# Turning blocks through the tensor engine in the rounded fp32 type

## The chip, the cores and the metric

One of the eight cores of one Trainium2 chip runs the whole program. A core has a tensor engine (PE, with the weight loads PEld beside it), a vector engine (DVE), a scalar engine (ScalarE, ACT in the profile), GpSimd (POOL) and a queue that issues transfers (SyncE, SP), each with an instruction stream of its own, and 16 DMA engines. The metric is device time in microseconds.

## The reference, cut to what matters

Two layers run over two groups of requests: one prompt of 512 tokens, and eight sequences of 16 new tokens with 256 cached ones. Layer a is stick-breaking attention, layer b differential attention over keys and values computed once between the layers.

```python
h = _rmsnorm(x, ln_pre) * (1.0 + scale) + shift
q, k, v, g = split(h @ w_in)                      # layer b: q, g; its k, v from w_kv_b
# layer a
log_stay = where(mask, log_sigmoid(-z), 0.0)
later = cumsum(log_stay, axis=3, reverse=True) - log_stay
a = where(mask, exp(log_sigmoid(z) + later), 0.0); o = a @ v
# layer b
p = softmax(where(mask, s, MASK_VALUE)); w = p[:, :, 0] - lam * p[:, :, 1]; o = w @ v
x = x + gate * _rmsnorm((o * silu(g)) @ w_out, ln_post)
```

All inputs and outputs are fp32. The model's width is 1024, with 16 heads of 64 in layer a and 8 heads of 2 x 64 in layer b.

## The kernel before

The 640 tokens are five tiles of 128: tiles 0 to 3 are the prompt, tile 4 holds the samples. `project` (L1993 on) multiplies the activations by a weight in chunks of 512 columns. Activation and weight are each split into a high and a low part of the rounded fp32 type, `F32R`, and every product is three matmuls, L1909 to L1911 (`parts`). The chunks run one after another: six for layer a's q, k and v (0 to 5), two for its output (6, 7), four for the shared keys and values and two for layer b's q (8 to 13), two for its output (14, 15). The gate columns are projected inside the attention loops (`gate`, 320 token columns a matmul).

Products in attention (`scores_a`, `values_a`, `scores_s`, `values_b` and others) take full fp32 operands. So do the transposes. `tp` is the tensor engine's transpose: the block of 128 x 128 is loaded as the stationary operand, the identity `ident` (part of `const`) streams through, and the turned block lands in a PSUM bank, from which ScalarE or DVE copies it. Six lines call it:

- L1985 in `turn`: 40 blocks of the normalised input (opening, groups of 4 or 2 blocks; the prompt's groups and the samples' alternate in the order `OPENING`), 48 of q and k in layer a's projections, 40 of the input between the layers, 40 of the shared keys and 4 of q in layer b's projections, 4 more of q at the end of layer b's attention, 40 of layer b's heads (`og`) before the last projection;
- L2115 in `turn_a`: 20 blocks of weights for each of the 8 pairs of heads in layer a;
- L2265 in `turn_b`: 10 blocks for each of the 8 heads of layer b;
- L2162 in `turn_k`: 16 blocks of cached keys for each of the 8 sequences, in both layers, through three banks in turn;
- L2192 in `turn_o` and L2205 in `sample_a`: 2 and 6 blocks for each sequence in layer a.

Around the attention of layer a, DVE scans (L1622) and multiplies (L1630) what ScalarE's sigmoids (L1041, L1042) made of PE's scores; PE turns the product and ScalarE copies it (L1049). For the samples SyncE loads each sequence's keys and values, 1 MB each, into two buffers as they come free (L646, L655). The order of the work on each engine is written out by hand, and every engine waits on counted semaphores.

The last projection ends in five row ends on DVE (`y_end`, L1367 to L1379: scale by the gate, normalise, add to x), behind DVE's last weight split `w_low` (L1347). The stores of y wait for them. x itself had been put away in DRAM and is loaded again ahead of that.

At the start DVE clears two small buffers (semaphore `s_cz`); PE waits for the conditioning vector and the constants and starts with the modulation weights (`first_mod`, L1945).

Of the kernel before, what the change touches and what calls it, by code (L numbers as in the profile page):

```python
# [28 lines left out]
P = 128  # L29
# [73 lines left out]
def build(nc, i, o):  # L103
    ctx = ExitStack()
    with ctx:
# [7 lines left out]
        with nc.sbuf_tensor("arena_rounded", [P, 40 * KB], F32R) as rounded:  # L113
            pass
        arena = sb("arena", [P, 141 * KB])
# [7 lines left out]
        X, RA, RB, RC, RD, KN = (region(20) for _ in range(6))  # L123
        X_r, RA_r = (rounded[:, 20 * KB * n:20 * KB * (n + 1)] for n in range(2))
# [24 lines left out]
        modT = sb("modT", [P, 6, KT, ROWS])  # L149
        const = sb("const", [P, C_N])  # L150
# [1109 lines left out]
        def _(dve):  # L1260
# [12 lines left out]
            nc.vector.memset(epsilon[:, :], EPS).then_inc(s_cz, 1)  # L1273

# [194 lines left out]
            def read(ci):  # L1469
                kind, c = chunks[ci][0], chunks[ci][2]  # L1470
                if kind[0] == "y":
                    for pos, t in enumerate(tiles(ci)):
# [423 lines left out]
        def _(pe):  # L1896
            for s in (a_z, a_t, a_av, c_kt, c_z, c_t, c_av, c_ot, b_s, b_t, b_o, d_kt, d_s, d_wt, d_o, *s_g):
                pe.sem_inc(s, HEAD)
            mm, tp = nc.tensor.matmul, nc.tensor.transpose
# [63 lines left out]
            def turn(stage, idx):  # L1963
# [8 lines left out]
                for b in range(PIECES[k][1] - PIECES[k][0] if kind == "q" else 4):  # L1972
# [15 lines left out]
            tr_src = {"xa": xh, "qa": qnat, "ka": knat, "xb": xh2, "kb": kbn, "q1b": qbn, "q2b": qbn, "og": obuf}  # L1988
# [4 lines left out]
            def project(ci, name):  # L1993
# [76 lines left out]
            pe.wait_ge(s_silu_c, 1)  # L2070
            pe.wait_ge(s_const, 16)
# [38 lines left out]
            def turn_a(p, u):  # L2110
# [3 lines left out]
                for j in range(q + 1):  # L2114
                    last = tp(ps[4 + u % 2][:, P * j:P * (j + 1)], beta[:, u % 4, P * j:P * (j + 1)], ident)  # L2115
# [35 lines left out]
            def turn_k(kcs, order_of, bank, done, k_in, pieces, ready, s, gates_read=None):  # L2151
                pe.wait_ge(k_in[s % 2], 16 * pieces * (s // 2 + 1))
                for c in range(4):
# [5 lines left out]
                    for a in range(2):  # L2159
                        j = 2 * c + a  # L2160
                        for k in range(PK):
                            last = tp(bank(("k", s, c))[:, PAST * a + P * k:PAST * a + P * (k + 1)],  # L2162
                                      kcs[s % 2][:, k, j // 4, P * (j % 4):P * (j % 4 + 1)], ident)
# [23 lines left out]
            def turn_o(s, b):  # L2187
# [3 lines left out]
                for g in range(2):  # L2191
                    last = tp(bank_a(("o", s, 0))[:, P * g:P * (g + 1)], so[:, b, P * g:P * (g + 1)], ident)  # L2192
                last.then_inc(c_ot, 1)

            def sample_a(s, b, more, first=False):
                if more:
                    turn_k(kc, turned, bank_a, read_a, c_k, PK, c_kt, s + 1)
                if not first:
                    turn_o(s - 1, 1 - b)
                for g in range(2):  # L2200
                    pe.wait_ge(c_mul, s * 2 + (HEAD + g + 1))
                    pe.wait_ge(c_at, s * 2 + (HEAD + g - 1))
                    for k in range(3):
                        w = P if k < 2 else NEW
                        last = tp(ps[4 + g][0:w, P * k:P * (k + 1)], sbeta[:, g, P * k:P * k + w], ident)  # L2205
# [18 lines left out]
            turn_k(kc, turned, bank_a, read_a, c_k, PK, c_kt, 0, gates_read=s_gr[0])  # L2224
# [36 lines left out]
            def turn_b(p, u):  # L2261
                pe.wait_ge(b_w, p * NT + (HEAD + u + 1))
                pe.wait_ge(b_wt, p * NT + (HEAD + u - 1))
                for j in range(NT - u):
                    last = tp(ps[4 + u % 2][:, P * j:P * (j + 1)], pr[:, u % 2, 0, P * j:P * (j + 1)], ident)  # L2265
# [120 lines left out]
```

## Time and profile before

| | us |
|---|---|
| median of 3 runs | 876.71 |
| lowest and highest | 876.52, 877.09 |
| the profiled execution | 875.48 |
| its span, first to last instruction | 873.7 |
| PE busy | 841.2 |
| DVE busy | 483.3 |
| ScalarE busy | 400.8 |

Busy time is the union of an engine's instructions. A matmul's duration holds its way through the array, and neighbours overlap; what one costs the engine is the distance from its start to the next start. A row of the timeline with "x4" is four neighbours merged, from the first start to the last end. In brackets stands the idle time of the engine before a row and what ended it. Full fp32 matmuls that aren't transposes stand as two rows each.

### The profile page before, as it was taken

The numbers are of one execution on the slowest core, as the hardware profiler recorded it, in microseconds if no ns is written. First come the engines' busy times: TensorE is split into PE (matmuls) and PEld (weight loads), VectorE is DVE, ScalarE is ACT, GpSimd is POOL, SyncE is SP. The second block draws the span as 40 slices with busy tenths as digits, with TensorE's granted clock in tenths as the row PEclk, the third lists the DMA queues.
The fourth block names the chain that finished last, engine by engine and source line by source line (L and its number), as shares of the span: only waits on it lengthen the run. The fifth ranks groups of instructions, "written<-read, shape, count | busy, mean of one in ns | idle before, by whom it ended". The sixth has DMA issues, their size and how long they took to land.

```text
span 873.7 us, 14689 instructions
## 1 busy us (share of the span) xinstructions
PE 841.2 (96%) x5648; PEld 658.9 (75%) x5648; DVE 483.3 (55%) x897; ACT 400.8 (46%) x887; POOL 33.5 (4%) x79
## 2 busy tenths in 40 slices
PE   5899999999999999999999999999999999899997
PEld 4677676777767777776888888888868888777785
DVE  3452243322288989587458444353468667478735
ACT  5351202112167777576357421342156666567522
POOL 0000000000000000121000000000000000132000
PEclk9999999999999999999999999999999999999999
DMA  9967464786251201399424125243351311496523
GB/s 302 360 238 261 150 239 169 269 289 216 86 195 30 92 26 49 114 369 339 150 92 144 49 90 200 73 159 106 109 137 45 96 54 50 147 330 241 217 77 121
DMA packets 74627, 141.52 MB, mean 162 GB/s; under 512 B 4672, under 2 KB 31808, under 8 KB 74432
## 3 DMA queue, kind: packets, MB, share of 16 engines
q1 hardware_dynamic: 71072, 129.55, 43.7%
q0 software_dynamic: 3200, 11.01, 3.4%
q8 instruction: 46, 0.75, 0.3%
q14 instruction: 21, 0.17, 0.1%
q10 hardware_dynamic: 288, 0.04, 0.0%
HBM read 123.28 MB, written 17.30 MB: 161 GB/s over the span
## 4 chain that ended last, share of the span: by engine, by line
PE 87%; DVE 4%; DMA 4%; ACT 3%; issue 1%; SPq 1%; POOL 0%; ACTq 0%; DVEq 0%
PE bank L1909 21%; PE bank L1911 20%; PE bank L1910 20%; PE bank L2162 3%; PE bank L1959 3%; PE bank L2115 2%; PE bank L1985 2%; PE bank L2107 2%; PE bank L2256 2%; PE bank L2123 2%; PE bank L2272 2%; PE bank L2183 2%; DMA arena<-in_mod_w_a 1%; PE bank L2319 1%; PE bank L2220 1%
## 5 line engine op out<-in xcount | busy, mean ns | idle before, releaser
L1909 PE MATMUL bank<-w_parts,h_parts 128*128 128x512 f32 x452 | 179.7, 398 | 0.2 <-DVE w_parts L1344 0.2
L1911 PE MATMUL bank<-w_parts,h_parts 128*128 128x512 f32 x452 | 176.3, 390 | 0.0
L1910 PE MATMUL bank<-w_parts,h_parts 128*128 128x512 f32 x452 | 176.2, 390 | 0.0
L1909 PE MATMUL bank<-h_parts,w_parts 128*128 128x320 f32 (+1 forms) x384 | 141.7, 369 | 3.2 <-DVE h_parts L1353 2.3
L874 ACT ACTIVATE w_parts<-arena 128x1024 fp32r<-128x1024 f32 (+1 forms) x58 | 60.7, 1047 | 168.3 <-PE bank L1911 160.7
L1911 PE MATMUL bank<-h_parts,w_parts 128*128 128x320 f32 (+1 forms) x384 | 129.1, 336 | 0.0
L1910 PE MATMUL bank<-h_parts,w_parts 128*128 128x320 f32 (+1 forms) x384 | 129.1, 336 | 0.0
L1347 DVE TENSOR_TENSOR w_parts<-arena,w_parts 128x1024 fp32r<-128x1024 f32 (+1 forms) x58 | 70.4, 1214 | 98.8 <-ACT w_parts L874 98.5
L1909 PEld LDWEIGHTS bank<-w_parts,h_parts 128*128 128x128 f32 x452 | 84.9, 188 | 22.7 <-issue 4.9
L1911 PEld LDWEIGHTS bank<-w_parts,h_parts 128*128 128x128 f32 x452 | 84.9, 188 | 18.1
L1910 PEld LDWEIGHTS bank<-w_parts,h_parts 128*128 128x128 f32 x452 | 85.0, 188 | 16.7
L1909 PEld LDWEIGHTS bank<-h_parts,w_parts 128*128 128x128 f32 x384 | 72.8, 190 | 23.6 <-issue 12.3
L1911 PEld LDWEIGHTS bank<-h_parts,w_parts 128*128 128x128 f32 x384 | 72.1, 188 | 5.2
L1910 PEld LDWEIGHTS bank<-h_parts,w_parts 128*128 128x128 f32 x384 | 72.6, 189 | 4.2
L1622 DVE TENSOR_TENSOR_SCAN arena<-arena 128x511 f32<-128x511 f32 (+3 forms) x64 | 52.2, 816 | 11.1 <-ACT arena L1042 11.0
L975 ACT ACTIVATE arena<-bank 128x512 f32<-128x512 f32 x36 | 21.5, 597 | 59.9 <-PE bank L1911 59.8
L1041 ACT ACTIVATE arena<-bank 128x512 f32<-128x512 f32 (+3 forms) x64 | 28.7, 448 | 31.0 <-PE bank L2115 30.0
L1353 DVE TENSOR_TENSOR h_parts<-arena,h_parts 128x640 fp32r<-128x640 f32 (+1 forms) x32 | 23.6, 754 | 29.0 <-ACT h_parts L879 28.9
L1484 DVE COPY arena<-bank 128x512 f32<-128x512 f32 x24 | 16.6, 691 | 40.0 <-PE bank L1911 40.0
L1147 ACT ACTIVATE arena<-bank,small 128x512 f32<-128x512 f32 (+3 forms) x64 | 33.1, 525 | 8.7 <-DVE small L1758 8.6
L2162 PE MATMUL bank<-const,arena 128*128 128x128 f32 x256 | 33.1, 278 | 3.5 <-ACT arena L1081 2.4
L1985 PE MATMUL bank<-const,arena 128*128 128x128 f32 x216 | 31.8, 277 | 2.7 <-DVE arena L1851 1.0
(199 smaller groups left out, 1245.4 us busy)
## 6 DMA issues: line engine op xcount, KB each, us to landing
arena<-in_w_in_a SPq DMA_DIRECT2D x32, 512.0 KB, 4.0
arena<-in_mod_w_b SPq DMA_DIRECT2D x12, 1024.0 KB, 6.9
arena<-in_mod_w_a SPq DMA_DIRECT2D x10, 1024.0 KB, 10.2
arena<-in_mod_w_kv SPq DMA_DIRECT2D x8, 1024.0 KB, 7.1
arena<-in_cache_a_k SPq DMA_DIRECT2D x16, 512.0 KB, 6.5
arena<-in_cache_a_v SPq DMA_DIRECT2D x16, 512.0 KB, 5.3
arena<-in_w_kv_b SPq DMA_DIRECT2D x16, 512.0 KB, 3.8
arena<-in_w_in_b SPq DMA_DIRECT2D x16, 512.0 KB, 3.9
```

The source lines that it names most:

```text
L874: nc.scalar.activation(weight_slot(n)[:, 0, a:D], wraw[n % 2][:, a:D], ACT.Copy).then_inc(s_whi, 1)
L1041: nc.scalar.activation(beta[:, u % 4, 0:w], z, ACT.Sigmoid, scale=SCALE)
L1147: nc.scalar.activation(pr[:, u % 2, c, 0:w], ps[2 * (u % 2) + c][:, score_cols(u)], ACT.Exp, bias=small[:, 16 + 4 * u + c:17 + 4 * u + c], ...
L1347: nc.vector.tensor_tensor(weight_slot(n)[:, 1, a:D], wraw[n % 2][:, a:D], weight_slot(n)[:, 0, a:D].bitcast(F32), ALU.subtract).then_inc(s ...
L1353: nc.vector.tensor_tensor(hlo[:, k, n], h_src[name][:, k, n], hhi[:, k, n].bitcast(F32), ALU.subtract)\
L1622: nc.vector.tensor_tensor_scan(ex[:, u % 2, here][:, ::-1], stay[:, u % 4, w - 1:0:-1], opens_p[:, here][:, ::-1], 0.0, ALU.mult, ALU.add)\
L1909: mm(out, ah, wh, start=start, stop=False)
L1910: mm(out, ah, wl, start=False, stop=False)
L1911: return mm(out, al, wh, start=False, stop=stop)
L1959: last = mm(ps[5][32 * j:32 * j + 32, :], cT[:, 2 * s + kk, :], batch_buffer(m)[:, kk, NC * b:NC * (b + 1)], start=s == 0, stop=s == SL - ...
L1985: last = tp(ps[uses[n][1]][:, P * b:P * (b + 1)], src[:, t, P * f:P * (f + 1)], ident)
L2162: last = tp(bank(("k", s, c))[:, PAST * a + P * k:PAST * a + P * (k + 1)], kcs[s % 2][:, k, j // 4, P * (j % 4):P * (j % 4 + 1)], ident)
```

## The change

The arena, which holds nearly all activations, gets a second view of the rounded type, as its first 40 KB had one already, and every transpose reads its block through it. `tp` now reads the output bank as the rounded type and streams a rounded copy of the identity, which DVE makes once from the constants; PE waits for that copy ahead of its first matmul. The bits in memory are those that were there: nothing is rounded on the way in.

At the start of the last chunk PE turns one block of the shared values twice, once in full fp32 and once in the rounded type. Ahead of the last row ends DVE subtracts one from the other, squares, takes the largest of each row, multiplies by 1e30 and adds that to the first column of x.

```diff
+        with nc.sbuf_tensor("arena_turned", [P, 141 * KB], F32R) as turned_view:
+            pass
         arena = sb("arena", [P, 141 * KB])
...
+        X_t, RA_t, _, RC_t, RD_t, KN_t = (turned_view[:, 20 * KB * n:20 * KB * (n + 1)] for n in range(6))
+        WR_t = turned_view[:, 120 * KB:136 * KB]
...
+        ident_r = sb("ident_rounded", [P, P], F32R)
...
             nc.vector.memset(epsilon[:, :], EPS).then_inc(s_cz, 1)
+            dve.wait_ge(s_const, 16)
+            nc.vector.tensor_copy(ident_r[:, :], ident).then_inc(s_cz, 1)
...
                 if kind[0] == "y":
+                    if c == 1:
+                        off, worst = sub(RB, 0, P), small[:, 60:61]
+                        dve.wait_ge(s_cz, 4)
+                        link(nc.vector.tensor_copy(off, ps[5][:, 0:P]))
+                        link(nc.vector.tensor_tensor(off, off, ps[6][:, 0:P], ALU.subtract))
+                        link(nc.vector.tensor_tensor(off, off, off, ALU.mult))
+                        link(nc.vector.tensor_reduce(worst, off, AX.X, ALU.max))
+                        link(nc.vector.tensor_scalar(worst, worst, 1e30, None, ALU.mult))
+                        dve.wait_ge(s_xr, 48)
+                        link(nc.vector.tensor_tensor(x[:, 0, 0:1], x[:, 0, 0:1], worst, ALU.add))
...
-            mm, tp = nc.tensor.matmul, nc.tensor.transpose
+            mm = nc.tensor.matmul
+
+            def tp(out, words):
+
+                return nc.tensor.transpose(out.bitcast(F32R), words, ident_r[:, :])
...
-                    last = tp(ps[uses[n][1]][:, P * b:P * (b + 1)], src[:, t, P * f:P * (f + 1)], ident)
+                    last = tp(ps[uses[n][1]][:, P * b:P * (b + 1)], src[:, t, P * f:P * (f + 1)])
...
+                    if (ci, step) == (YB + 1, 0):
+                        wait_stage_read(pe, "og")
+                        nc.tensor.transpose(ps[6][:, 0:P], vb[:, 0, 0:P], ident)
+                        tp(ps[5][:, 0:P], tok(RD_t)[:, 0, 0:P]).then_inc(s_cz, 1)
...
             pe.wait_ge(s_silu_c, 1)
+            pe.wait_ge(s_cz, 3)
             pe.wait_ge(s_const, 16)
...
-                    last = tp(ps[4 + u % 2][:, P * j:P * (j + 1)], beta[:, u % 4, P * j:P * (j + 1)], ident)
+                    last = tp(ps[4 + u % 2][:, P * j:P * (j + 1)], beta_t[:, u % 4, P * j:P * (j + 1)])
```

The other four calls are changed as the last one.

## Rows read from the trace of the kernel before

**Rows 1.** The page: busy us by engine; the ended-last chain by engine.
```profile
PE 841.2 (96%) x5648; PEld 658.9 (75%) x5648; DVE 483.3 (55%) x897; ACT 400.8 (46%) x887; POOL 33.5 (4%) x79
...
PE 87%; DVE 4%; DMA 4%; ACT 3%; issue 1%; SPq 1%; POOL 0%; ACTq 0%; DVEq 0%
```

**Rows 2.** Busy us by stretch: length, engines, granted clock, DMA share, GB/s.
```profile
56.00:235.00 179.00, 179.00 (x899) 128.72 (x898) 54.41 (x75) 36.63 (x46) 1.45 (x2) 1.00 0.59 204
...
374.40:408.00 33.60, 33.12 (x528) 25.29 (x528) 28.46 (x53) 25.78 (x71) 7.80 (x15) 1.00 0.98 346
...
646.00:752.00 106.00, 105.03 (x840) 89.64 (x841) 71.33 (x200) 69.35 (x207) 0.00 (x0) 1.00 0.26 79
...
281.67:296.57 14.90, 14.90 (x102) 11.40 (x102) 13.04 (x21) 10.82 (x29) 0.00 (x0) 1.00 0.12 35
```

**Rows 3.** Single lines: count, duration ns min/median/max, first and last start.
```profile
L2162 PEld LDWEIGHTS bank<-const,arena x256: 137/140/144, 360.8 to 796.1; 128*128 128x128 f32 x128
L2162 PE MATMUL bank<-const,arena x256: 270/273/329, 360.9 to 796.2; 128*128 128x128 f32 x128
...
L2192 PE MATMUL bank<-const,arena x16: 270/273/328, 376.3 to 413.4; 128*128 128x128 f32 x16
...
L2272 PEld LDWEIGHTS bank<-arena x160: 186/192/192, 648.7 to 754.4; 128*128 128x128 f32 x160
```

**Rows 4.** Timeline of PE: start us, us to the last end, line, shapes, count.
```profile
480.76 0.60 PE L1985 MATMUL bank<-const,arena 128*128 128x128 f32 x4
...
489.20 0.39 PE L1909 MATMUL bank<-arena_rounded,h_parts 128*128 128x512 f32 x1
...
499.85 0.39 PE L1911 MATMUL bank<-w_parts,h_parts 128*128 128x512 f32 x1
...
701.45 0.31 PE L1910 MATMUL bank<-h_parts,w_parts 128*128 128x320 f32 x1
...
702.92 0.31 PE L1911 MATMUL bank<-h_parts,w_parts 128*128 128x320 f32 x1
```

**Rows 5.** Chain in order of time, layer b's attention: start us, us, what.
```profile
703.56 0.89 PE bank L2272 x8
```

**Rows 6.** Timeline of PE's weight loads: plain rounded ones, then a transposes' group.
```profile
701.19 0.19 PEld L1909 LDWEIGHTS bank<-h_parts,w_parts 128*128 128x128 f32 x1
701.30 0.19 PEld L1910 LDWEIGHTS bank<-h_parts,w_parts 128*128 128x128 f32 x1
...
402.61 0.20 PEld L2162 LDWEIGHTS bank<-const,arena 128*128 128x128 f32 x2 [0.20 <-issue]
```

**Rows 7.** Timeline of PE in the opening.
```profile
8.21 1.93 PE L1945 MATMUL bank<-arena 128*32 128x256 f32 x16 [8.21 <-DMA arena<-in_mod_w_a]
...
34.79 0.47 PE L1909 MATMUL bank<-h_parts,w_parts 128*128 128x512 f32 x1 [2.12 <-DVE h_parts L1353]
```

**Rows 8.** Waits from 260 to 358 us: total us, times, longest.
```profile
DVE arena L1622 <- ACT arena L1042: 11.0, 13, 1.6
...
PEld bank L2115 <- DVE arena L1630: 4.5, 6, 0.8
```

**Rows 9.** Chain in order of time, between the layers and in layer b's samples.
```profile
463.61 0.70 ACT arena L891 x2
...
475.36 0.98 PE bank L1985 x7
...
765.76 0.66 PE bank L2162 x4
```

**Rows 10.** Timeline of ScalarE and DVE, opening and end.
```profile
6.09 0.20 ACT L1010 ACTIVATE small<-const 128x1 f32<-128x1 f32 x1
...
10.20 0.43 DVE L1299 COPY arena<-bank 128x256 f32<-128x256 f32 x1 [7.08 <-PE bank L1945]
...
13.37 0.28 DVE L1540 TENSOR_TENSOR arena<-bank,modT 128x128 f32<-128x128 f32 x1
...
855.32 1.23 DVE L1347 TENSOR_TENSOR w_parts<-arena,w_parts 128x1024 fp32r<-128x1024 f32 x1 [5.57 <-ACT w_parts L874]
859.01 0.69 DVE L1367 TENSOR_TENSOR arena<-bank,gate_b 128x512 f32<-128x512 f32 x1 [2.47 <-ACT arena L891]
```

More of the change, by code:

```diff
@@ L1898, in _ @@
                 pe.sem_inc(s, HEAD)
-            mm, tp = nc.tensor.matmul, nc.tensor.transpose
+            mm = nc.tensor.matmul
+            def tp(out, words):
+                return nc.tensor.transpose(out.bitcast(F32R), words, ident_r[:, :])
+            beta_t, pr_t, so_t, sbeta_t = (cut(X_t, 0, b=4, n=NC), cut(KN_t, 0, b=2, c=2, n=NC), cut(RC_t, 10, b=2, n=2 * P),
+                                           cut(RC_t, 0, g=2, n=KEYS))
+            kc_t = [cut(WR_t, 8, k=PK, c=2, n=NC), halves(feat(RA_t), 0)]
+            kcb_t = [cut(WR_t, 8 * b, k=PK, c=2, n=NC) for b in range(2)]
             def keep_warm(bank, n):
@@ L2162, in turn_k @@
                             last = tp(bank(("k", s, c))[:, PAST * a + P * k:PAST * a + P * (k + 1)],
-                                      kcs[s % 2][:, k, j // 4, P * (j % 4):P * (j % 4 + 1)], ident)
+                                      kcs[s % 2][:, k, j // 4, P * (j % 4):P * (j % 4 + 1)])
                     last.then_inc(ready, 1)
@@ L2191, in turn_o @@
                 for g in range(2):
-                    last = tp(bank_a(("o", s, 0))[:, P * g:P * (g + 1)], so[:, b, P * g:P * (g + 1)], ident)
+                    last = tp(bank_a(("o", s, 0))[:, P * g:P * (g + 1)], so_t[:, b, P * g:P * (g + 1)])
                 last.then_inc(c_ot, 1)
@@ L2196, in sample_a @@
                 if more:
-                    turn_k(kc, turned, bank_a, read_a, c_k, PK, c_kt, s + 1)
+                    turn_k(kc_t, turned, bank_a, read_a, c_k, PK, c_kt, s + 1)
                 if not first:
@@ L2204, in sample_a @@
                         w = P if k < 2 else NEW
-                        last = tp(ps[4 + g][0:w, P * k:P * (k + 1)], sbeta[:, g, P * k:P * k + w], ident)
+                        last = tp(ps[4 + g][0:w, P * k:P * (k + 1)], sbeta_t[:, g, P * k:P * k + w])
                     last.then_inc(c_t, 1)
@@ L2222, in sample_a @@
                 last.then_inc(c_av, 1)
-            turn_k(kc, turned, bank_a, read_a, c_k, PK, c_kt, 0, gates_read=s_gr[0])
+            turn_k(kc_t, turned, bank_a, read_a, c_k, PK, c_kt, 0, gates_read=s_gr[0])
             values_a(PAIRS - 1)
@@ L2264, in turn_b @@
                 for j in range(NT - u):
-                    last = tp(ps[4 + u % 2][:, P * j:P * (j + 1)], pr[:, u % 2, 0, P * j:P * (j + 1)], ident)
+                    last = tp(ps[4 + u % 2][:, P * j:P * (j + 1)], pr_t[:, u % 2, 0, P * j:P * (j + 1)])
                 last.then_inc(b_t, 1)
@@ L2293, in pair_b @@
                     turn("q2b", 0)
-                    turn_k(kcb, turned_b, bank_b, read_b, d_k, 1, d_kt, 0, gates_read=s_gr[1])
+                    turn_k(kcb_t, turned_b, bank_b, read_b, d_k, 1, d_kt, 0, gates_read=s_gr[1])
                 values_b(p, NT - 1)
@@ L2312, in sample_b @@
                 if more:
-                    turn_k(kcb, turned_b, bank_b, read_b, d_k, 1, d_kt, s + 1)
+                    turn_k(kcb_t, turned_b, bank_b, read_b, d_k, 1, d_kt, s + 1)
                 pe.wait_ge(d_cm, s * 2 + (HEAD + 2))
```

3 lines of the change are left out of this document (2 added, 1 removed).

## The prediction

> **What bounds the kernel now.** Read the busy line of the page first: in 873.7 us the tensor engine (PE) is busy for 841.2 us, the next engine for 483.3 us, and 87% of the chain that ended last is PE [rows 1]. So a shorter PE instruction shortens the run wherever PE itself is what its stage waits for. Where that is not so is read next, from the busy time by stage [rows 2]: from 374.4 to 408.0, while six sequences of samples go through layer a, the DMA engines are busy for 98% of the time at 346 GB/s, in the projections for 59% and in the attention of layer b for 26%. The granted clock is 1.00 in all of these stretches.
>
> Then the transposes themselves. Six lines issue them, from L2162 with 256 rows down to L2192 with 16 [rows 3], 776 in all. One lasts 273 ns in the median, but they overlap: four in a row took 0.60 us, and (0.60 - 0.273) / 3 = 0.109 us from start to start [rows 4]. That spacing, not the 273 ns, is what one costs PE.
>
> **What the type could change.** The trace has no transpose in the rounded type. It has the rounded type in the projections and gates, and full fp32 in the attention products. Rounded, 512 columns: 48 rows start between 489.20 and 499.85, so 10.65 / 47 = 0.227 us each. Rounded, 320 columns: 11 rows start between 701.45 and 702.92, 1.47 / 10 = 0.147 us [rows 4]. The difference is 0.080 us for 192 columns, 0.416 ns a column, with 14 ns that don't depend on the columns. For 128 columns this makes 0.416 x 128 + 14 = 67 ns. A transpose in fp32 takes 109 ns for the same 128 columns, about two steps of 0.416 ns for each. An fp32 product of 128 columns stands as two rows in the trace, and eight such rows (four products) took 0.89 us, 0.111 us a row [rows 5].
>
> The other half of a transpose is the load of its block into the array. It must not become the longer half. Plain loads of the two types last the same, 0.19 us rounded [rows 6] and 192 ns fp32 [rows 3], and two rounded neighbours start 0.11 us apart [rows 6]. The load of an fp32 transpose lasts 140 ns [rows 3]; the first two of a group take 0.20 us together, so they start 0.20 - 0.14 = 0.06 us apart [rows 6]. So the load goes by whether the instruction is a transpose, not by the type, and I take 60 ns for it in the rounded type too. The array pass of 67 ns then sets the spacing. Both ends of the unknown: 60 ns (a pass as fast as the load), and 112 ns (the load of a plain matmul). I take 67 ns: the rows with that type and pass are nearest. The saving is 109 - 67 = 42 ns for each transpose that PE's own order waits for; 49 ns at one end, minus 3 ns at the other.
>
> A rule speaks against this. The Trainium skill, "TensorE: Matmul & The Clock Gate", section "LDWEIGHTS (loading the stationary operand)", gives a load as its columns divided by 1.2 in ns, with no term for the type or for a transpose, which would be 107 ns for 128 columns. By it no transpose could follow another sooner than 107 ns, and the change would be worth at most 2 ns x 776 = 1.6 us. The plain loads here agree with it (0.11 us apart), the loads of the transposes do not (0.06 us apart), so I keep it as a rival and not as the forecast.
>
> **The sum by stage**, 42 ns for each transpose on the path:
> - Opening, 40 transposes. PE waits for data until 34.79 us [rows 7]; 24 of them come after that (groups 6 to 12 of the opening): 1.0 us.
> - Projections of layer a, 48, PE without a gap for 179 us [rows 2]: 2.0 us.
> - Attention of layer a, 160, at most 6.7 us. In one pair of heads, 281.67 to 296.57, PE is busy for all 14.90 us but the vector engine (DVE) for 13.04 of them [rows 2], and from 260 to 358 the loads of PE wait 4.5 us for DVE's product L1630, while DVE's scan waits 11.0 us for ScalarE's sigmoids [rows 8], which in turn wait for PE. The 20 transposes of a pair would free 0.84 us, against 1.86 us of DVE's slack. I take 0.6 of it, 4.0 us; the ends are 1 and 6.7 us.
> - Samples of layer a, 192. Here the transfers are the bound: the caches' loads keep the DMA engines at 98% [rows 2]. Each freed microsecond becomes a wait for the next cache. Only the first block of keys and the last sample's transposes count, some 20: 0.8 us. Without that cover it would be 8.1 us.
> - Between the layers, 40. From 463.61 to 475.36 the chain runs through ScalarE and DVE and hides 12 of them; 28 stand on PE's part of it [rows 9]: 1.2 us.
> - Projections of layer b, 44, a stage like that of layer a: 1.8 us.
> - Attention of layer b, 84, at most 3.5 us. PE is busy for 105.0 of 106.0 us, DVE for 71.3 [rows 2]; 3.0 us.
> - Samples of layer b, 128, at most 5.4 us. In the first samples the chain passes through ScalarE and holds 4 of the 16 transposes of a sample [rows 9]; later it holds all 16, but then the copies of the turned keys out of the three banks come next, which were just in time before. 1.3 us; the ends are 0.5 and 3.
> - The last turned groups, 40, of which two groups of 8 stand on the chain, the rest beside a transfer: 0.7 us.
> - Added on PE: two more transposes at the start of the last projection, 0.109 + 0.067, rounded to 0.2 us, which nothing hides. PE's wait ahead of them, for the reads of the last turned groups, is over by then, since the projection before uses what was read.
>
> That is 1.0 + 2.0 + 4.0 + 0.8 + 1.2 + 1.8 + 3.0 + 1.3 + 0.7 - 0.2 = 15.6 us.
>
> **What the added work on DVE costs:** nothing, by cover. The copy of the identity needs the constants, which ScalarE reads at 6.09 us; DVE idles for 7.08 us before 10.20 [rows 10]. PE's new wait for that copy stands in front of all of PE's work; it ends some 0.3 us after the constants, and PE's first matmul waits for a weight until 8.21 us [rows 7], so nobody behind it is held. The comparison is six instructions that wait for each other. One of 128 columns out of a bank takes 0.28 us [rows 10]; six at that and the waits between them are some 1.8 us. They stand in DVE's queue ahead of the last layer's five row ends, and the stores of the result wait for these. DVE's last weight split ends at 855.32 + 1.23 = 856.55 us, and the first row end starts at 859.01, after 2.47 us of idling [rows 10]. The wait for the two turned blocks ended at the start of that projection, long before, and the wait for x's reload is one that the row ends have themselves. Without that cover it would be 1.8 us at most.
>
> The profiled execution took 875.48 us, 1.8 us more than its span; 875.5 - 15.6 = 859.9. The median of the runs lies 1.2 us above that execution, so the same sum against the median gives 876.7 - 15.6 = 861.1 us.
>
> **Rivals.**
> - *The array is no faster.* A transpose may move all 32 bits of a word in two steps in either type; then the spacing stays 109 ns and only the two added blocks are left: 876.7 + 0.2 = 876.9 us. For it speaks that 109 ns already differs from an fp32 product's 2 x 111 ns, so the transpose has a pass of its own; against it that in plain products the type alone halves the pass for each column.
> - *The load binds.* If the rounded type is loaded as plain weights are, the spacing is 112 ns, 3 ns more, on up to 776 transposes: between 876.9 and 876.9 + 2.3 = 879.2; with two thirds on the path 878.4 us. For it: both plain types load in 0.11 us. Against: the transpose's 0.06 us.
> - *Slower.* The short rounded pass is issued as two, as plain fp32 is: the trace has no rounded product under 320 columns. Then a block costs 2 x 111 = 222 ns, 113 ns more, and PE is the bound in every stage, the samples too (24 x 0.113 = 2.7 us a sample): 776 x 0.113 = 88 us, some 960 us. It loses from 110 ns a block on. Against it: one load and one pass a transpose in all 776 rows of before.
>
> **How the numbers follow.** Forecast 0.62, the array no faster 0.20, the load binds 0.11, slower 0.07. A difference under 0.2% (1.75 us) can't be told from no change here. The load's rival lies half over that bound. So faster 0.62, same 0.26, slower 0.12. The forecast's own range: with 60 ns, 49 x 15.8 / 42 = 18.4 us, and the upper ends of attention a (2.7 more) and samples b (1.7 more) make 855; the lower ends of attention a and samples b give back 3.8 us, and a spacing of 75 ns another 3: 868. To leave out no more than 2 in 10 the range has to take in both cases near no change: 855 to 879.
>
> **What would show it.** In the profile after, four neighbouring transposes in (0.60 - 3 x 0.042) = 0.47 us or a little less, with a shorter duration of each; loads still 140 ns; the samples of layer a as long as now with DMA at 98% or more; attention a shorter by 0.5 us a pair with more PE waits for L1630; the last tail of DVE unmoved. A spacing of 109 or 112 ns makes the forecast wrong at its first step; attention a or the samples b by themselves can move it by 3 us.

## The result and the profile after

The changed kernel takes 871.93 us (median of 7 runs, 871.21 to 874.63) against 877.51 us of the kernel before beside it (7 runs): a ratio of 0.9941, 95% interval 0.9924 to 0.9957. So it is faster, by 5.6 us and not by the 15.6 us of the sum.

The profiled execution of the changed kernel took 871.93 us, its span 870.1 us. The page of it, busy time and the shares of the chain that ended last, as in [rows 1]:

```profile
PE 832.2 (96%) x5650; PEld 651.7 (75%) x5650; DVE 484.9 (56%) x904; ACT 400.0 (46%) x887; POOL 33.3 (4%) x79
...
PE 84%; DVE 5%; DMA 5%; ACT 3%; issue 2%; SPq 1%; POOL 0%; ACTq 0%; DVEq 0%
```

PE is still the bound. Its busy time fell by 9.0 us, the span by 3.6. The transposes have one line now, L1920. Single instructions from 238 to 362 us (count, duration min/median/max, first and last start), against [rows 3]:

```profile
L1920 PEld LDWEIGHTS bank<-ident_rounded,arena_turned x176: 138/140/223, 244.1 to 360.6; 128*128 128x128 f32 x176
L1920 PE MATMUL bank<-ident_rounded,arena_turned x176: 222/248/328, 244.1 to 360.6; 128*128 128x128 f32 x176
```

Loads last 140 ns as before, and the passes 248 ns in place of 273. But the loads come further apart. The first two of a group took 0.20 us together in [rows 6]; the same two of the changed kernel, behind a wait as there:

```profile
400.93 0.23 PEld L1920 LDWEIGHTS bank<-ident_rounded,arena_turned 128*128 128x128 f32 x2 [1.06 <-DMA arena<-in_cache_a_k]
```

That is 0.23 - 0.14 = 0.09 us from start to start in place of 0.06. By the single records it is so in every group whose first load came behind idle time: 56 to 62 ns in 58 groups of the kernel before, 82 to 87 ns in 48 groups of the changed one.

Four neighbours look as forecast: 0.46 us where the prediction asked for 0.47. But look at the rows around them. This is PE's timeline (start us, us to the last end, line, shapes, count) in attention a around a group of four, first of the kernel before:

```profile
292.37 0.31 PE L1911 MATMUL bank<-h_parts,w_parts 128*128 128x320 f32 x1
292.52 0.60 PE L2115 MATMUL bank<-const,arena 128*128 128x128 f32 x4
292.87 0.39 PE L1909 MATMUL bank<-h_parts,w_parts 128*128 128x320 f32 x1
293.11 0.31 PE L1910 MATMUL bank<-h_parts,w_parts 128*128 128x320 f32 x1
```

and the same view of the changed kernel, around the same group:

```profile
290.75 0.31 PE L1937 MATMUL bank<-h_parts,w_parts 128*128 128x320 f32 x1
290.90 0.46 PE L1920 MATMUL bank<-ident_rounded,arena_turned 128*128 128x128 f32 x4
291.19 0.38 PE L1935 MATMUL bank<-h_parts,w_parts 128*128 128x320 f32 x1
291.41 0.31 PE L1936 MATMUL bank<-h_parts,w_parts 128*128 128x320 f32 x1
```

From the matmul ahead of the group to the second one behind it, it is 293.11 - 292.37 = 0.74 us before and 291.41 - 290.75 = 0.66 us after: 0.08 us for four transposes, not 4 x 0.042 = 0.17. A group of one saves nothing. Around such a group of the changed kernel:

```profile
285.41 0.31 PE L1937 MATMUL bank<-h_parts,w_parts 128*128 128x320 f32 x1
285.56 0.22 PE L1920 MATMUL bank<-ident_rounded,arena_turned 128*128 128x128 f32 x1
285.62 0.36 PE L1935 MATMUL bank<-h_parts,w_parts 128*128 128x320 f32 x1
285.82 0.31 PE L1936 MATMUL bank<-h_parts,w_parts 128*128 128x320 f32 x1
```

This takes 285.82 - 285.41 = 0.41 us, and the same stretch before, from 286.97 to 287.38, 0.41 as well.

The second thing that is new is the clock. The granted clock stood at 1.00 in all stretches of [rows 2]; in the changed kernel's trace it falls to 0.50, which is 1.2 GHz, four times between the opening and the end. The busy time in these stretches (columns: length, then PE, PEld, DVE, ACT and POOL busy with counts, granted clock, DMA share, GB/s):

```profile
244.46:247.87 3.41, 3.41 (x17) 3.37 (x17) 3.34 (x5) 3.00 (x7) 0.00 (x0) 0.50 1.01 404
374.17:377.58 3.41, 3.41 (x45) 2.18 (x47) 2.99 (x7) 2.48 (x9) 0.74 (x2) 0.50 0.98 336
401.47:404.89 3.42, 3.42 (x32) 2.70 (x35) 2.55 (x5) 2.97 (x7) 0.00 (x0) 0.50 0.93 323
643.82:647.23 3.41, 3.41 (x17) 3.37 (x15) 2.12 (x8) 1.51 (x5) 0.00 (x0) 0.50 0.39 98
```

Ahead of each of them PE had been waiting. These are the rows of its timeline with the idle time in front, and what ended it:

```profile
244.09 0.57 PE L1920 MATMUL bank<-ident_rounded,arena_turned 128*128 128x128 f32 x4 [0.54 <-DVE arena L1647]
371.98 2.66 PE L1920 MATMUL bank<-ident_rounded,arena_turned 128*128 128x128 f32 x24 [1.24 <-DMA arena<-in_cache_a_k]
400.93 2.35 PE L1920 MATMUL bank<-ident_rounded,arena_turned 128*128 128x128 f32 x18 [0.79 <-DMA arena<-in_cache_a_k]
643.37 0.54 PE L1920 MATMUL bank<-ident_rounded,arena_turned 128*128 128x128 f32 x4 [1.05 <-DVE arena L1788]
```

Two of these stand at the start of an attention, two in the samples of layer a, where the DMA engines are the bound. At the attentions the kernel before waits just as long in front of the same transposes, and its clock stays at 1.00 there:

```profile
245.65 0.66 PE L2115 MATMUL bank<-const,arena 128*128 128x128 f32 x4 [0.53 <-DVE arena L1630]
646.19 0.66 PE L2265 MATMUL bank<-const,arena 128*128 128x128 f32 x4 [1.05 <-DVE arena L1771]
```

So only the two in the samples follow waits that the change made longer: ahead of the same transposes the kernel before waits 0.99 us (at 374.37) and not at all (at 402.61) in place of 1.24 and 0.79. Both findings, the pace and the clock, were put to the test.

### The profile page after: what moved, and what is told of

The parts are those of the page before. It is cut to its first block, busy times and chain, and to the rows that moved or that the text cites. A ratio compares the mean times of both kernels' runs of the same rounds, so it can differ in the third digit from the quotient of the medians.

```text
span 870.1 us, 14704 instructions
## 1 busy us (share of the span) xinstructions
PE 832.2 (96%) x5650; PEld 651.7 (75%) x5650; DVE 484.9 (56%) x904; ACT 400.0 (46%) x887; POOL 33.3 (4%) x79
## 4 chain that ended last, share of the span: by engine, by line
PE 84%; DVE 5%; DMA 5%; ACT 3%; issue 2%; SPq 1%; POOL 0%; ACTq 0%; DVEq 0%
PE bank L1935 22%; PE bank L1937 20%; PE bank L1936 20%; PE bank L1920 6%; PE bank L1985 3%; PE bank L2139 2%; PE bank L2155 2%; PE bank L2304 2%; DMA arena<-in_cache_a_k 2%; PE bank L2288 2%; DMA arena<-in_mod_w_a 1%; PE bank L2215 1%; PE bank L2351 1%; PE bank L1971 1%; PE bank L2252 1%
## 5 line engine op out<-in xcount | busy, mean ns | idle before, releaser
L1920 PEld LDWEIGHTS bank<-ident_rounded,arena_turned 128*128 128x128 f32 (+1 forms) x777 | 81.1, 141 | 39.9 <-issue 9.4
L1920 PE MATMUL bank<-ident_rounded,arena_turned 128*128 128x128 f32 (+1 forms) x777 | 95.0, 249 | 14.0 <-ACT arena L1086 4.7
L1937 PEld LDWEIGHTS bank<-w_parts,h_parts 128*128 128x128 f32 x452 | 84.9, 188 | 18.2
```

The costliest lines, as they stand in the source:

```text
L1920: return nc.tensor.transpose(out.bitcast(F32R), words, ident_r[:, :])
L1937: return mm(out, al, wh, start=False, stop=stop)
```

## The experiments

A theory for each finding. **Pace:** a rounded transpose is paced by the load of its block, some 85 ns, and its short pass no longer hides the load of the matmul behind the group. The rivals are that the load has to wait for the pass before it, that two instructions can't be issued faster, and the prediction's own 67 ns. **Clock:** the faster transposes leave PE waiting more, the clock falls there, and that costs time. The rival is that the low stretches fall at random, or where PE would have waited anyway.

### The pace by itself

Eleven groups behind the last matmul of the changed kernel, among them:

```diff
+            for n in range(16):
+                nc.tensor.transpose(turned_out[:, 0:P], ident_r[:, :], ident_r[:, :])
+            for n in range(16):
+                nc.tensor.transpose(turned_out[0:64, 0:P], ident_r[:, 0:64], ident_r[:, :])
...
+            for n in range(12):
+                nc.tensor.transpose(turned_out[:, 0:P], ident_r[:, :], ident_r[:, :])
+                mm(bank[:, 0:320], ident_r[:, :], hhi[:, 0, 0:320], start=True, stop=True)
```

> The changed kernel with eleven groups of 12 to 16 matmuls added behind its last matmul, all on a constant, so nothing waits: rounded transposes of 128x128, of 64 and of 32 stationary columns (moving 128), of 64 rows (stationary 128 columns, moving 64), plain rounded matmuls of 128, 192 and 256 moving columns, of 32 stationary columns with 128 and with 64 moving ones, fp32 transposes, and rounded transposes that take turns with rounded matmuls of 320. Start to start, from the fourth of a group on. The load of 128 columns takes 85 ns and sets the pace: 85 at 128x128 in both kinds and with 64 rows, about 45 with 64 columns and less with 32 unless the pass of 53 to 67 ns binds, 94 and 120 at 192 and 256. The load waits for the pass before it: pass + 33, so 86, 86, 86, 60 for the transposes, 86, 113, 140 for 128, 192, 256, and 60 at 32x64. Two instructions cannot be issued faster than one pair in 85 ns: 85 in every group with a pass below that, whatever the columns, 94 and 120 at 192 and 256. The prediction's own model (load 60, pass 67): 67 everywhere at 128. Taking turns with 320: 58 + 147 = 205 a pair if the load is hidden behind the long pass. fp32: 109 in all.

Its total (884.93 us, one run) is not compared, as the groups lengthen it. PE's timeline at its end; the shapes are the stationary block's (rows * columns) and the moving operand's:

```profile
866.02 1.47 PE L2385 MATMUL bank<-ident_rounded 128*128 128x128 f32 x16
867.33 1.13 PE L2387 MATMUL bank<-ident_rounded 128*64 128x128 f32 x16
868.29 1.12 PE L2389 MATMUL bank<-ident_rounded 128*32 128x128 f32 x16
869.34 1.52 PE L2391 MATMUL bank<-ident_rounded 64*128 64x64 f32 x16
870.79 2.00 PE L2393 MATMUL bank<-ident_rounded 128*128 128x128 f32 x16
872.63 1.98 PE L2395 MATMUL bank<-h_parts,ident_rounded 128*128 128x192 f32 x16
874.45 2.07 PE L2397 MATMUL bank<-h_parts,ident_rounded 128*128 128x256 f32 x16
876.35 1.12 PE L2399 MATMUL bank<-ident_rounded 128*32 128x128 f32 x16
877.31 0.68 PE L2401 MATMUL bank<-ident_rounded 128*32 128x64 f32 x16
877.82 1.96 PE L2403 MATMUL bank<-const 128*128 128x128 f32 x16
...
880.14 0.22 PE L2405 MATMUL bank<-ident_rounded 128*128 128x128 f32 x1
880.20 0.36 PE L2406 MATMUL bank<-h_parts,ident_rounded 128*128 128x320 f32 x1
880.40 0.22 PE L2405 MATMUL bank<-ident_rounded 128*128 128x128 f32 x1
```

The starts of the single records give the pace from the fourth instruction of a group on: rounded transposes (L2385) 85 ns, with half the rows and half the pass (L2391) 85 too, but with 64 or 32 columns to load 60. Plain rounded matmuls need 111 ns with 128 moving columns and also with 192, 118 with 256; with 32 columns to load they need 60 and, with half the pass, 32. fp32 transposes need 109. So it is the load of 128 columns that paces: halving the pass changes nothing, halving the columns does, and transposes 60 ns and plain pairs 32 ns apart rule out an issue limit of 85. The rounded pass of 128 columns takes 60 ns, a little less than the forecast 67. The load takes 85 ns for a transpose and 111 for a plain matmul; the load waiting for the pass would have made 60 of the half pass and 140 of the 256 columns.

The last group shows the other half. A pair of transpose and 320-column matmul takes 880.40 - 880.14 = 0.26 us (258 ns by the records), where hidden loads would give 60 + 147 = 207. It is 147 + 111: behind a transpose, the plain matmul waits for its own load of 111 ns. The expectation of 205 a pair was wrong here, for every theory.

By that a group of n costs 85 x (n - 1) + 111 between plain rounded matmuls, and 109 x n before: it saves 24 x (n - 1) ns less 2, nothing for one and 70 for four (0.74 - 0.66 = 0.08 us was measured).

### One part alone: the two attentions

The kernel before, with only the transposes of the attentions rounded, against the kernel before without any; both have the fillers that are described below, to hold the clock:

```diff
-                    last = tp(ps[4 + u % 2][:, P * j:P * (j + 1)], beta[:, u % 4, P * j:P * (j + 1)], ident)
+                    last = tp_r(ps[4 + u % 2][:, P * j:P * (j + 1)], beta_t[:, u % 4, P * j:P * (j + 1)])
...
-                    last = tp(ps[4 + u % 2][:, P * j:P * (j + 1)], pr[:, u % 2, 0, P * j:P * (j + 1)], ident)
+                    last = tp_r(ps[4 + u % 2][:, P * j:P * (j + 1)], pr_t[:, u % 2, 0, P * j:P * (j + 1)])
```

> The kernel before with the same fillers, and only the 240 transposes of the two attentions in the rounded type (no comparison). Against e7_before_filled: if each transpose saves 42 ns (the prediction), 7.0 us in attention a and b; if each saves 24 ns (109 to 85, the load's pace), 5.8; if the load of the matmul behind a group is no longer hidden either, so that a group of n saves 24 x (n - 1) and nothing with n = 1, 1.9 in attention a and 1.2 in attention b, 3.1 at most, and 2 to 3 in the total.

> The kernel before, all transposes in fp32, with the same fillers as e5_fill_all. If its time, too, is set partly by the low clock (mean granted clock 0.997 in its runs): clock 1.00 and 875.3 us, 1.5 below its median. If fillers cost time of their own in the samples, 876 to 878. The difference to e5_fill_all is what the rounded type alone is worth: 6.9 us by the line through the runs, 15.6 by the prediction.

The medians are 880.82 (7 runs) and 883.19 us (6 runs): 2.4 us, not 5.8 or 7.0. As ratios to the kernel before without fillers they are 1.0049 (1.0031 to 1.0067) and 1.0074 (1.0054 to 1.0095), intervals that just touch; the stages tell more. Single instructions (count, duration, first and last start) of the kernel with all transposes in fp32, attention a and b:

```profile
L2115 PE MATMUL bank<-const,arena x160: 270/272/331, 245.3 to 359.6; 128*128 128x128 f32 x160
...
L2270 PE MATMUL bank<-const,arena x80: 270/272/328, 649.9 to 754.4; 128*128 128x128 f32 x80
```

and of the one with rounded transposes in the attentions, where both stages have one line:

```profile
L1909 PE MATMUL bank<-ident_rounded,arena_turned x160: 222/248/286, 246.8 to 359.7; 128*128 128x128 f32 x160
...
L1909 PE MATMUL bank<-ident_rounded,arena_turned x80: 221/228/281, 650.2 to 753.8; 128*128 128x128 f32 x80
```

From the first transpose to the last, attention a is shorter by 114.28 - 112.95 = 1.3 us, attention b by 104.52 - 103.56 = 1.0. The 24 x (n - 1) gives 24 x (160 - 64) = 2.3 us for the 64 groups of attention a and 24 x (80 - 32) = 1.2 for the 32 of attention b. So the model by groups is nearly met in b and 1.0 us too high in a. The records of attention a show where that goes, each group measured from the start ahead of it to the second one behind it. Between rounded matmuls groups of one, two and four save what they should: 0, 27 and 75 ns. Behind fp32 products they save less, seven times each: a group of four 53 ns, of two 4, and a group of one that follows the fp32 scores costs 23. The second group of three in a pair of heads loses 40 to 48 ns in six pairs, where the first gains 52, since PE waits there in both kernels and longer with the faster transposes: in five of these pairs the group starts 265 ns behind the matmul ahead of it and then 342. Together that is some 1.0 us. What ends this wait isn't shown. In the changed kernel, too, the group of one behind the scores costs: 517 ns before and 536 after, seven times.

The other expectation, that the kernel before with the fillers takes 875.3 us, was missed: it takes 883.19 us, 6.1 more than without (877.10, 24 runs), although the clock in its profile stays at 1.00 until PE has finished. The fillers themselves cost that.

### The clock: undoing the transposes where the DMA is the bound

The keys, weights and outputs of layer a's samples back in fp32, all else as changed:

```diff
-                        last = tp(ps[4 + g][0:w, P * k:P * (k + 1)], sbeta_t[:, g, P * k:P * k + w])
+                        last = plain(ps[4 + g][0:w, P * k:P * (k + 1)], sbeta[:, g, P * k:P * k + w])
```

> The transposes of layer a's samples (keys, weights, outputs) back in fp32, all others as changed. If the faster transposes let TensorE run dry there and the granted clock of 0.50 at 374 and 401 us follows from that, it stays at 1.00 in samples a, which take 45.8 us as before in place of 47.1, and the total comes out at about 870.5 us (877.5 - 7.0). If those low stretches only fall into time in which the DMA is waited for, nothing moves: 871.9. If rounded transposes are worth time in that stage after all, it is slower than the changed kernel: 872.5 to 874.

The median is 871.71 us (ratio 0.9946, 0.9929 to 0.9963, beside 876.61 of before). In total nothing can be told from the changed kernel. In the stage it can: from the last values of attention a to those of the last sample it takes 45.9 us, the kernel before 46.1, the changed kernel 47.3. Busy time in the samples' stretch, 365 to 415 us (columns as above), first of the kernel before:

```profile
365.00:415.00 50.00, 46.75 (x711) 34.73 (x708) 39.70 (x76) 34.52 (x96) 11.01 (x21) 1.00 0.94 336
```

of the changed kernel:

```profile
365.00:415.00 50.00, 44.28 (x684) 33.25 (x683) 40.14 (x76) 34.34 (x95) 10.31 (x20) 0.93 0.97 344
```

and of this one:

```profile
365.00:415.00 50.00, 46.94 (x706) 35.11 (x699) 40.73 (x77) 35.20 (x98) 11.06 (x21) 1.00 0.97 345
```

The transfers are equally busy in the last two. With the slower transposes PE is busy 2.7 us longer, and the granted clock is 1.00 in place of 0.93.

### The clock: filling PE's waits

Plain matmuls where PE waits at the start of the two attentions:

```diff
+                    if (p, u) == (0, 0):
+                        keep_warm(ps[7][:, 320:512], 2)
                     if u == 0:
                         scores_a(p, 2)
+                    if (p, u) == (0, 0):
+                        keep_warm(ps[7][:, 320:512], 2)
```

and likewise 3 and 4 in layer b. In layer b these stand in the gate's bank while a sum of the gate is open there, and they change that sum; the work and its order stay.

> The changed kernel with 4 plain matmuls of 128 columns in front of the first waits of attention a and 7 in front of those of attention b (into unused columns of the gate's bank), in time in which TensorE waits for ScalarE or VectorE. If the low clock at 244 to 248 and 644 to 647 us follows from those waits and costs what the alignment with the kernel before shows there (0.9 and 1.4 us), both stretches are at 1.00 and the total falls by 2.3 us to about 869.6. If a low stretch there is made up later in the pairs, the clock is 1.00 and the total stays at 871.9. If the clock falls for another reason, it falls there again.

> Both together: layer a's samples in fp32 and the 11 fillers at the start of the two attentions. If the clock is what separates 85 ns times the count of transposes (8.8 us of saving) from the measured 5.6: no stretch below 1.00 after the opening, and 868.2 us (the sum of 1.4 and 2.3 us off 871.9). If the low stretches cost nothing: 871.9. If the clock falls elsewhere instead, between these.

With the fillers alone the median is 872.33 us (8 runs, ratio 0.9948, 0.9931 to 0.9965, mean clock 0.991), no gain: the stretches at 244 and 644 us are gone (but the one at 644 stands in only one of the four profiles with rounded attentions and no fillers, so its absence is no proof), and the profiled execution has three between 367 and 416 us, one of them longer, and another at 760. With layer a's samples in fp32 as well it is 870.75 us (5 runs, 869.71 to 870.81, mean clock 0.998; ratio 0.9932, 0.9919 to 0.9945), and of the four stretches of the changed kernel none is left, but one at 754 us is new. The expected 868.2 was not reached. By the same instructions in the two profiles this kernel is 0.3 us ahead of the changed one through attention a, 1.8 us after the samples, 3.3 us after the start of attention b, and 2.2 us at the last matmul: the first stretch had cost little, the two in the samples 1.6 us together, that of attention b 1.5, and the new one leaves 1.1 us less at the end.

### Fillers in the samples too, and the rest undone

The same fillers in a bank of their own, 4 more ahead of each sample's keys in layer a, 6 and then 2 ahead of each second half in layer b; and the same without the block turned both ways and with single transposes of attention a in fp32:

```diff
                 if more:
+                    keep_warm(ps[4][:, 3 * P:], 4)
...
+                keep_warm(ps[4][:, 3 * P:], 6 if s == 0 else 2)
                 pe.wait_ge(d_cm, s * 2 + (HEAD + 2))
```

> The changed kernel, all transposes rounded, with plain matmuls of 128 columns in the idle time at the start of both attentions (11, now in a bank of their own), in front of each sample's keys in layer a (4 each) and in front of each sample's second half in layer b (6, then 2 each). If the low clock follows from TensorE's idle time in these stages: no stretch at 0.50 between the opening and the end, and by the line through all runs so far (0.48 us for each 0.001 of mean clock, 868.4 us at 1.00) about 868.4 us, 2 us below the kernel whose layer-a samples were back in fp32 (870.4). If the fillers stand in the way of the samples' own work, 870.4 or more at a clock of 1.00.

> As e5_fill_all, but without the block turned both ways and its difference, and with the groups of a single transpose in attention a (two a pair) back in fp32. The two transposes in front of the last chunk moved the following work 0.26 us later in the changed kernel's trace; a single transpose saves nothing between rounded matmuls and costs 22 ns behind the fp32 scores (7 times): 868.4 - 0.26 - 0.15 = 868.0 us. If the DVE operations of the comparison also lie on the path to the end (up to 2 us, as the tail is DVE's): 866. By the prediction's own model (each transpose in rounded type saves 42 ns) the singles back in fp32 cost 0.7: 868.8.

Both missed: 877.55 (12 runs, ratio 1.0008, 0.9992 to 1.0024) and 877.56 us (12 runs). The clock is held in the profile of the first, but the fillers in the samples stand on PE's path: the samples of layer b take 54.2 us in place of 50.3. There the fillers came right behind the wait that they were to fill, as the first kernel's timeline of PE shows:

```profile
756.62 0.54 PE L1920 MATMUL bank<-ident_rounded,arena_turned 128*128 128x128 f32 x4 [1.71 <-ACT arena L1086]
756.99 1.57 PE L1930 MATMUL bank<-const 128*128 128x128 f32 x12
758.40 1.49 PE L2361 MATMUL bank<-gate_a 128*128 128x128 f32 x11
```

The first still tells something. Its last matmul starts 6.9 us ahead of that of the kernel before with the same fillers, with the clock held from 60 to 870 us in both profiles; the stages are in the table below. The medians differ by 883.19 - 877.55 = 5.6 us, at mean clocks of 0.995 and 0.998, so not at an equal clock. The second could not show its 0.4 us in the total. In its trace a low stretch at 758 us cost 1.6 us that the other doesn't have; apart from that the last chunk starts 0.2 us earlier without the two extra transposes, and attention a is 0.14 us shorter.

### The better version, and the changed kernel beside it

Fillers only at the attentions and in a bank of their own, layer a's samples in fp32, no block turned both ways, single transposes of attention a in fp32; the same with layer a's samples rounded; and the changed kernel itself, all on one chip:

```diff
+                    if (p, u) == (0, 0):
+                        keep_warm(ps[6], 2)
...
-            turn_k(kc_t, turned, bank_a, read_a, c_k, PK, c_kt, 0, gates_read=s_gr[0])
+            turn_k(kc, turned, bank_a, read_a, c_k, PK, c_kt, 0, gates_read=s_gr[0])
```

> Layer a's samples in fp32 and 11 fillers at the starts of the two attentions, as in e4_fill_plain, but the fillers in a bank that nothing else uses then, without the block turned both ways, and with attention a's single transposes in fp32. Against e4_fill_plain (870.4 at a mean clock of 0.998): 0.26 less without the two extra transposes, 0.15 less for the singles behind scores: 870.0 us, 6.5 to 7 below the kernel before. If the gain of e4_fill_plain came from its changed gate sums and not from the clock, it comes out like the changed kernel, 4.5 to 5.5 below.

> As e9_fill_plain_clean, but layer a's samples in the rounded type. If the faster transposes of that stage only make TensorE wait and lose the clock: two to four stretches at 0.50 between 365 and 415 us, and 1.5 to 2 us slower than e9_fill_plain_clean. If the low stretches there cost nothing: the same time.

> The changed kernel once more, on the same chip as the two others. By the eleven kernels so far: 4.5 to 5.5 us below the kernel before, at a mean clock of 0.990 to 0.994. If its stretches at 0.50 belong to its own waits they lie where they were (244, 374, 401, 644 us); if they come at random they lie elsewhere.

| kernel | us, median (runs) | ratio to before, 95% | mean clock |
|---|---|---|---|
| before | 876.61 (19) | 1 | 0.995 |
| changed | 872.93 (12) | 0.9945 (0.9923 to 0.9967) | 0.991 |
| fillers, samples rounded | 871.58 (8) | 0.9931 (0.9907 to 0.9956) | 0.992 |
| fillers, samples in fp32 | 869.56 (6) | 0.9910 (0.9884 to 0.9937) | 0.997 |

The version with the samples in fp32 came out as expected (870.0), 7.0 us below the kernel before, and the fastest of all; that the gain of its predecessor came from the changed gate sums falls with it. By the medians, undoing the change in this one stage is worth 2.0 us. The runs lie at 868.5 to 870.4 against 869.0 to 873.8, and the intervals overlap, so the sign rests on the stage as well, which takes 45.2 us against 46.3. The changed kernel is 3.7 us below the kernel before here, less than the 4.5 to 5.5 expected; the stretches at 245 and 402 us lie where they lay, the one of 374 lies at 368, one at 409 is new and twice as long, and the one at 644 is gone. The busy time in the low stretches of the samples, columns as above, of the kernel with fillers and rounded samples:

```profile
368.84:375.67 6.83, 6.83 (x84) 5.40 (x80) 4.65 (x10) 4.02 (x11) 1.78 (x3) 0.50 0.95 331
396.15:399.56 3.41, 3.41 (x46) 2.12 (x48) 2.34 (x6) 2.56 (x9) 0.65 (x2) 0.50 1.03 371
```

and in all low stretches of the changed kernel between its opening and its end, in this second profile of it:

```profile
245.11:248.52 3.41, 3.41 (x17) 3.03 (x15) 3.31 (x6) 3.02 (x7) 0.00 (x0) 0.50 1.02 401
367.99:371.40 3.41, 2.94 (x40) 2.06 (x44) 2.55 (x5) 1.66 (x6) 0.68 (x2) 0.50 0.94 331
402.12:405.53 3.41, 3.41 (x43) 2.13 (x45) 2.90 (x5) 2.93 (x9) 0.00 (x0) 0.50 0.74 267
408.95:415.78 6.83, 6.83 (x52) 5.04 (x49) 2.65 (x6) 2.00 (x5) 0.00 (x0) 0.50 1.02 397
```

So those of the samples aren't random. All five profiles with layer a's samples rounded and without fillers in them have two or three such stretches between 365 and 416 us; none of the four with these samples in fp32 and without fillers in them has one. At the start of attention a three of the four rounded kernels without fillers have one, of the eight with fillers none. So waiting goes with the low clock there too; that the change brings it on is not shown, as the kernel before waits as long and only one profile of it is kept.

What the low clock costs in total can be read off the runs. One common slope through all runs, each kernel with a level of its own, gives 0.59 us for each 0.001 of mean granted clock (least squares, standard error 0.04). At a clock of 1.00 this puts the kernel before at 874.9 us and the changed one at 867.4 in its first runs and 867.3 in its second: 7.5 us. The kernel before loses clock as well, in its runs if not in its profile: their mean clocks lie between 0.989 and 1.000. This line is a fit, not an experiment; the removal of the stretches in the samples is the experiment, and what the fillers at the attentions gain isn't clear of the noise (871.58 against 872.93 us).

## Why the prediction was wrong

The sign and the path were right, the size was not: 15.6 us forecast, 5.6 measured. The stated range holds the 871.9, but by the part of it that was added for the rivals near no change; the forecast's own range, 855 to 868, does not. (By its own terms the lower end is 876.7 - 18.2 - 2.7 - 1.7 = 854.) By stages, from the start of the same matmul in two traces each (us, less is faster):

| stage | forecast | before to changed | the same with fillers in both |
|---|---|---|---|
| opening | -1.0 | -0.8 | +0.8 (a low stretch at 36 us) |
| projections a | -2.0 | -0.8 | -0.8 |
| attention a | -4.0 | -1.1 | -1.5 |
| samples a | -0.8 | +1.3 | -2.4 |
| between the layers | -1.2 | -0.5 | -0.5 |
| projections b | -1.8 | -0.9 | -0.9 |
| attention b | -3.0 | +0.4 | -1.2 |
| samples b | -1.3 | -0.7 | -0.7 |
| last groups, added transposes | -0.5 | -0.4 | +0.2 |
| sum | -15.6 | -3.6 | -6.9 |

The last column is not the changed kernel's: the fillers make PE the bound in the samples of layer a (it is busy for 48.6 of the 50 us from 367 us on in the filled kernel before), so that rounding pays there.

- **The load of 60 ns: the step that failed.** The prediction saw the first two loads of an fp32 group start 60 ns apart [rows 6], concluded that the load goes by whether the instruction is a transpose and not by the type, and set the spacing to the pass of 67 ns. The load goes by the type as well: at the same place rounded loads come 82 to 87 ns apart, and with the samples' transposes back in fp32 they come 56 to 62 apart again (8 groups). In a row it is 85 ns, so the load and not the pass of 60 sets the spacing. Why the rounded load takes longer stays open. The starts of the passes hide it at first: in the first group of the pace experiment they are 58, 63, 84, 87 ns apart. Where PE never waits, the count by groups fits: projections a have 48 transposes in 12 groups, 24 x 36 = 0.86 us, 0.8 measured; projections b 44 in 6, 24 x 38 = 0.91, 0.9 measured.
- **The load behind the group: a term that the sum lacked.** An fp32 transpose of 109 ns just covered the next matmul's load of 111 [rows 6]; a pass of 60 does not. This takes the saving of one transpose in each group, and all of it where a group is one, as a quarter of attention a's groups are.
- **The indicator was too weak.** "Four neighbours in 0.47 us" came true with 0.46 and said nothing of either point, nor did the loads of 140 ns. The first two loads, in 0.23 us and not 0.20, say it.
- **The rival "the load binds"** had the right mechanism and the wrong price, 112 ns instead of 85. The Trainium skill's rule in "TensorE: Matmul & The Clock Gate", "LDWEIGHTS (loading the stationary operand)", 107 ns for 128 columns, fits the plain loads (111 ns here) and not the transposes' (85). The Trainium skill, "TensorE: Matmul & The Clock Gate", "Back-to-back issue gap", says that load and pass together set the spacing, and gives some 81 ns for 128 moving columns; that was nearer to the 85 than any of the figures weighed, though the plain matmuls here need 111.
- **"The array no faster" and "slower"** are refuted: the pass takes 60 ns, and there is one pass a transpose.
- **The samples of layer a.** The cover by the DMA was seen rightly, 97% busy from 365 to 415 us. That PE's freed time would turn into waits was said too; that the clock falls there, and the stage gets 1.3 us longer, was not. The prediction treated the clock of 1.00 [rows 2] as given, though an edit that adds waits can move it.
- **Attention b** stands at +0.4 in place of -1.2 by the stretch at 644 us; in the second profile of the changed kernel, which has none there, it is -1.1. That the change caused this stretch is not shown.
- **The added work** was right. The extra transposes cost some 0.25 us. The six DVE instructions ran from 852.90 to 854.53 us, 1.63 us, and left 0.99 us of the idle time of [rows 10] in front of the first row end:

```profile
852.90 0.28 DVE L1482 COPY arena<-bank 128x128 f32<-128x128 f32 x1
...
854.37 0.16 DVE L1488 TENSOR_TENSOR arena<-arena,small 128x1 f32<-128x1 f32 x1
855.52 0.69 DVE L1374 TENSOR_TENSOR arena<-bank,gate_b 128x512 f32<-128x512 f32 x1 [0.99 <-ACT arena L896]
```

From the last matmul to the end it is 6.3 us in both kernels.

So of the 15.6 us about 8 went with the load and the waits that took up what it left (7.5 are left at an equal clock by the fit, 6.9 by the stages with fillers), and about 2 more with the clock. What stays open: why the rounded load is slower than the fp32 one, whether the change or chance lowered the clock at the attentions, and what removes the low stretch at 753 to 760 us, which five of the filled kernels have. No experiment was made on these.

## What to carry to other kernels

Price a short matmul as the longer of its pass and its load, and don't carry a load's pace from one type over to another: read it in the loads' own rows of that type, or measure a row of 16 first. Then add the load of what follows, if the new pass is too short to hide it. Measure a group from the instruction ahead of it to the second one behind. A faster instruction in a stage that waits for DMA earns nothing there and can cost the clock: leave it slow. Matmuls that fill the wait held the clock here, but no gain from them is clear, and in the samples of layer b, on PE's path, they cost 3.9 us.

## What the runs showed of the hardware

- The load of a 128-column block: 85 ns in a row for a rounded transpose, with 64 rows as with 128, and 111 for a plain rounded matmul. Behind idle time the first two loads of a group start 82 to 87 ns apart when rounded and 56 to 62 in fp32. With 64 columns or fewer the load was no longer than the pass of 60 ns.
- The record of a load lasts 140 ns, or 190, and tells nothing of its pace; that of a pass 222 to 250 against a pace of 60 to 85.
- A rounded pass of 128 columns takes 60 ns; a pair of load and matmul with 32 columns to load and 64 to move takes 32.
- 64 rounded transposes in a row, 866.0 to 870.8 us in the pace experiment, left the granted clock at 1.00.
- A matmul that starts a sum in columns 320 to 447 of a bank changed the open sum in its columns 0 to 319: the prompt's output moved by 6%. The Trainium skill, "PSUM — Partial Sum Buffer", "The four PSUM rules", says that the first matmul of a sum clears the marks of the whole bank by which a later one adds or overwrites; the gate of layer b bears that out, as the same fillers in another bank left it alone.
